# Projections and attention values of a hybrid encoder in one float32 product instead of three float16 products

## The chip, the cores and the metric

The kernel runs on one core of one Trainium2 chip. The metric is the device time of one execution in microseconds (us). Five engines of the core work side by side and meet only at semaphores: TensorE (PE; its weight loads are listed as PEld), VectorE (DVE), ScalarE (ACT), GpSimd (POOL) and SyncE (SP), which here only issues DMAs.

## The reference

Two layers over 512 tokens of width 1024, all in float32. Layer 0 mixes tokens by neighbourhood attention on an 8x64 grid (12 heads of 64), layer 1 by a bidirectional mLSTM (4 heads of 192). Both run 4 heads of attention over 256 memory rows beside the mixer, share one output projection, and end in a mixture of experts (top 1 of 4 groups, top 2 of its 8 experts, SwiGLU).

```python
mem_kv = (mem @ w_mem_kv).reshape(B, N_MEM, 2, MEM_HEADS, MEM_DH)
for layer in range(DEPTH):                       # DEPTH = 2
    if layer % 2 == 0:
        proj = x @ na_w_in[j]                    # 512 x 1024 times 1024 x 2560
        tok = neighbourhood_attention(q, k, v, na_rpb[j])
    else:
        proj = x @ ml_w_in[j]                    # 512 x 1024 times 1024 x 3344
        tok = mlstm_mixer(proj[..., :ML_PROJ], ...)
    mixed = concatenate([tok, memory_attention(q_mem, mem_k, mem_v)], -1)
    x = layer_norm(ALPHA * x + mixed @ w_out[layer], ...)
    x = layer_norm(ALPHA * x + hierarchical_moe(x, ...), ...)
```

## The kernel before

The two layers are written out by hand, engine by engine; each engine's program is a fixed list, and the engines are tied by semaphores. Per layer the stages are: turn `x` (`XT`, 8 tiles of 128x512), projection, attention, in layer 1 the mLSTM, output projection, norm, turn again, routing, the loop over blocks of 32 rows of the experts, and combination with the second norm.

**Projection and output projection.** A weight matrix comes in chunks of 256 columns (1 MB each): 10 in layer 0 (three `v`, three `q`, three `k`, one `m` for the memory queries), 13 in layer 1 (`q`, `k`, `m` with 16 gate columns, `v`, `o`), and 4 for each output projection. SP loads a chunk into one of two staging halves of `AREA` (`load_chunk`). ACT writes `W_SCALE` times the chunk as float16 (`chunk_high_part`), DVE writes what is left as float16 (`chunk_low_part`), both into `RING`. The turned `x` is split the same way by `high_out` (ACT) and `low_out` (DVE). PE then makes three float16 products for every tile of the contraction (`products`, L631): high by high, high by low, low by high. In chunks `q`, `k` and `m` the weights are the stationary operand and 512 tokens move; in `v`, `o` and output chunks 128 tokens are stationary and 256 columns move. Each chunk fills two PSUM banks. Banks go round in an order of jobs (`job_order`), and each job is drained by ACT or DVE.

**Attention.** A unit is one pair of heads over 128 queries and 256 keys: 24 units of neighbourhood attention and 8 of memory attention in layer 0, 8 of memory attention in layer 1. They run as a pipeline of steps; in step s PE makes the scores of unit s (L701, or L695 for memory), turns the probabilities of unit s-2 (L711), and multiplies the turned probabilities of unit s-3 by the values (L729). DVE adds the bias and takes the maximum (L1377, L1380; for memory L1367), ACT takes the exponentials (L1111). The turned probabilities are split like the weights: ACT writes the high part (L1101), DVE the low part (`probs_low`, L1384), and L729 has twelve float16 products a unit. When a group is done, DVE divides by the sums (`heads_out`, L1399), PE turns the result (`mix`, L744), and DVE writes it into `XT` as high part (L1413) and low part (L1416). A few products of constants (`keep_busy`, L576) stand where PE would wait.

**What is float32 already.** The keys and values of the memory (L614, L620), the scores, the routing (L829) and the experts' three products (L886, L908) are float32 products. L886 and L908 read expert weights that SP loads through nine 2 MB slots in `RING` and `XT`.

Of the kernel before, what the change touches and what calls it, by code (L numbers as in the profile page):

```python
# [38 lines left out]
F16 = mybir.dt.float16  # L39
# [48 lines left out]
W_SCALE = 256.0  # L88
X_SCALE = 16.0
XW_SCALE = X_SCALE * W_SCALE  # L90
# [56 lines left out]
def job_order(layer):  # L147
    order = [(("xT", k), "dve") for k in range(KT)]
    if layer == 0:
        order += [(("memT", k), ("act", "dve")[k % 2]) for k in range(4)]  # L150
    for kind, c, _, _ in chunk_list(layer):
# [6 lines left out]
        for s in range(2):  # L158
            drain = ("dve" if kind == "v" else ("act", "dve")[s]) if layer == 0 else "act"
# [20 lines left out]
def encoder(nc, x, mem, w_mem_kv, na_w_in, na_rpb, ml_w_in, ml_conv_w, ml_conv_b, ml_gate_b, ml_norm_g, w_out,  # L180
# [3 lines left out]
    with ctx:  # L184
# [26 lines left out]
        memv = sb("memv", [P, 2, 2, MEM_W], F16)  # L211
# [22 lines left out]
        def ring(off, *dims):  # L234
# [5 lines left out]
            elif len(dims) == 3:  # L240
# [7 lines left out]
        v_win = ring(6144, 2 * NBLK * TOKEN_W).bitcast(F16).rearrange("p (b a f) -> p b a f", b=2 * NBLK, a=2)  # L248
        bias_tab = ring(12288, 3, NA_HEADS, ROWS * KC)
        rpb_tab = ring(21504, NA_HEADS, RPB_RUN)  # L250
        v_nat = ring(24704, TT * TOKEN_W).bitcast(F16).rearrange("p (t a f) -> p t a f", t=TT, a=2)
# [46 lines left out]
        probT = [v.rearrange("p b n -> p (b n)").bitcast(F16).rearrange("p (b a n) -> p b a n", b=2, a=2)  # L298
                 for v in (probT0, probT1)]

        XT16 = XT[:].rearrange("p k t -> p (k t)").bitcast(F16).rearrange("p (a k t) -> p a k t", a=2, k=KT)
# [27 lines left out]
        def chunk_parts(l, n):  # L329

            width = chunks[l][n][3] if n < n_proj[l] else 256
            if n < n_proj[l]:
                at = (27776, 17440)[l] + (2048, CHUNK)[l] * (n % 2)
# [4 lines left out]
        def chunk_staged(l, n):  # L338
            width = chunks[l][n][3] if n < n_proj[l] else 256
            return chunk_buf[n % 2][:, 0:KT * width].rearrange("p (k f) -> p k f", f=width)  # L340
# [9 lines left out]
        def chunk_number(l, n):  # L350

            return n + 1 + (n_proj[0] + 4 if l else 0)
# [19 lines left out]
        chunk_high, chunk_low, t_high = sem("chunk_high"), sem("chunk_low"), sem("t_high")  # L372
# [5 lines left out]
        probsT_high, v_high = sem("probsT_high"), sem("v_high")  # L378
# [65 lines left out]
        def wait_chunk_place(eng, l, n):  # L444

            c = n - n_proj[l]
            if l == 0 and n == 1:
                wait_full(eng, 0, ("memT", 3))
# [5 lines left out]
            elif c == 1:  # L454
                if l == 0:
                    eng.wait_ge(mix_ready[0], last_mix_round(0, len(block_kinds(0)) - 1))
                else:
                    eng.wait_ge(num_full, 16)
            elif c >= 2:
                wait_full(eng, l, ("out", c - 2, 1))  # L460
            elif n >= 2:
                kind, i = chunks[l][n - 2][:2]
                wait_full(eng, l, (kind, i, 1))
# [55 lines left out]
        def routing_views(l):  # L519

            base = chunk_buf[(n_proj[l] + 3) % 2]
# [26 lines left out]
        def ln1_params(l):  # L548

            return chunk_buf[(n_proj[l] + 2) % 2][:, 0:2 * D].rearrange("p (a d) -> p a d", d=D)  # L550
# [13 lines left out]
        def _(pe):  # L564
# [87 lines left out]
            def projection(l):  # L652
                for c, (kind, i, _, width) in enumerate(chunks[l]):
# [4 lines left out]
                    pe.wait_ge(chunk_low, chunk_number(l, c))  # L658
                    w = chunk_parts(l, c)
                    first = width - 256  # L660
                    if first:
                        bank = begin(l, ("gates", 0))
                        for t in range(TT):
                            mm = products(bank[:, 16 * t:16 * t + 16], XT16[:, :, :, t * P:(t + 1) * P], w[:, :, :, 0:16])
                        mm.then_inc(bank_full[l], 1)
                    for s in range(2):
# [3 lines left out]
                        if kind in "qkm":  # L670
                            mm = products(bank, w[:, :, :, first + s * P:first + (s + 1) * P], XT16, x_there)
                        else:
                            for j in range(2):
                                t = 2 * s + j
                                mm = products(bank[:, 256 * j:256 * j + 256], XT16[:, :, :, t * P:(t + 1) * P], w,
# [5 lines left out]
            def attention(l):  # L681
# [33 lines left out]
                def values(n, u):  # L715
# [6 lines left out]
                    for j in range(2):  # L722
                        dst = PS[:, 4 + par, (2 * i + j) * HD:(2 * i + j + 1) * HD]
                        h = 2 * (2 * i + j) + par
                        for kt in range(2):
                            for x, (a, b_) in enumerate(((0, 0), (0, 1), (1, 0))):
                                vals = (memv[:, b_, kt, h * HD:(h + 1) * HD] if is_mem
                                        else v_win[:, 2 * b + kt, b_, h * HD:(h + 1) * HD])
                                mm = nc.tensor.matmul(  # L729
                                    dst, probT[l][:, n % 2, a, (2 * j + kt) * P:(2 * j + kt + 1) * P], vals,  # L730
                                    start=(kt == 0 and x == 0), stop=(kt == 1 and x == 2))
# [77 lines left out]
            def output_projection(l):  # L809
                for c in range(4):  # L810
                    pe.wait_ge(chunk_low, chunk_number(l, n_proj[l] + c))
                    w = chunk_parts(l, n_proj[l] + c)
                    for s in range(2):
                        bank = begin(l, ("out", c, s))
                        for j in range(2):
# [4 lines left out]
                            mm = products(bank[:, 256 * j:256 * j + 256], XT16[:, :, :, t * P:(t + 1) * P], w, there)  # L820
# [138 lines left out]
        def _(sp):  # L959
            def load_chunk(l, n):  # L960
                if n >= 2:
# [1002 lines left out]
```

## Time and profile before

| | |
|---|---|
| median of three runs | 1689.58 us (1686.88 to 1691.39) |
| the profiled execution, own time | 1686.2 us |
| its span, first to last instruction | 1684.3 us |
| granted TensorE clock, mean | 0.935 |
| PE busy | 1328.0 us (79%) |
| DVE busy | 632.8 us (38%) |
| ACT busy | 385.2 us (23%) |
| DMA, mean | 284 GB/s |

The span is a chain of stages with different limits, so the shares of busy time say little by themselves. The two expert loops take 464 us and 487 us of the span. A matmul's listed duration holds the time it needs to run through the array; the spacing of matmuls in a dense stretch is a stretch's length over its count. A float32 product stands in the trace as two matmul records and two weight loads; a float32 transpose as one.

### The profile page before, as it was taken

How to read it: one execution, taken by the hardware profiler on the slowest of the kernel's cores; microseconds unless marked ns; L12 is line 12 of the kernel's file. 1: busy time of each engine (PE TensorE's matmuls, PEld its weight loads, DVE VectorE, ACT ScalarE, POOL GpSimd, SP SyncE). 2: the span in 40 equal slices, each digit the busy share in tenths (PEclk: the TensorE clock that was granted, in tenths of full speed). 3: DMA queues.
4: the chain of work that ended last, by engine and by line, in shares of the span. 5: the costliest groups of instructions: out<-in, count | busy, mean ns of one | idle time of the engine just before them, and what ended most of it. 6: DMA issues, size and time to landing. Idle time of an engine off the chain costs nothing.

```text
span 1684.3 us, 53882 instructions
## 1 busy us (share of the span) xinstructions
PE 1328.0 (79%) x22438; PEld 994.1 (59%) x22439; DVE 632.8 (38%) x1544; ACT 385.2 (23%) x843; POOL 79.5 (5%) x78
## 2 busy tenths in 40 slices
PE   7999988787878766573999999997887766777770
PEld 6646676565657655462448754665775555666560
DVE  2326955521212211114982456646222111111126
ACT  2224623211111111111434332232111111111111
POOL 1310000000000000003100010000000000000005
PEclk9999999899989989997999999998999889899895
DMA  9741047499999999997433200383899999999964
GB/s 308 210 136 30 2 193 308 170 422 426 422 423 421 426 421 423 422 425 255 86 103 100 80 1 1 136 336 130 334 427 423 422 421 424 423 422 422 425 263 153
DMA packets 127938, 478.83 MB, mean 284 GB/s; under 512 B 25681, under 2 KB 71008, under 8 KB 111488
## 3 DMA queue, kind: packets, MB, share of 16 engines
q1 hardware_dynamic: 105648, 450.72, 67.0%
q10 hardware_dynamic: 18624, 14.44, 2.6%
q0 software_dynamic: 3600, 12.74, 2.1%
q8 instruction: 48, 0.79, 0.2%
q14 instruction: 18, 0.15, 0.0%
HBM read 455.96 MB, written 18.77 MB: 282 GB/s over the span
## 4 chain that ended last, share of the span: by engine, by line
PE 39%; DMA 23%; DVE 12%; SPq 10%; ACTq 6%; issue 6%; ACT 3%; POOL 0%; DVEq 0%; POOLq 0%
PE PS L631 19%; SPq L970 9%; DMA RING<-in_moe_w 9%; DMA y_rows<-AREA 7%; PE PS L908 6%; DMA XT<-in_moe_w 6%; ACTq L1300 4%; PE PS L886 3%; PE PS L797 2%; DVE X L1462 1%; PE PS L576 1%; ACT AREA L1297 1%; SPq L973 1%; PE PS L829 1%; PE PS L857 1%
## 5 line engine op out<-in xcount | busy, mean ns | idle before, releaser
L886 PE MATMUL PS<-RING,AREA 128*32 128x128 f32 x12032 | 382.9, 287 | 120.2 <-DMA RING<-in_moe_w 80.1
L886 PEld LDWEIGHTS PS<-RING,AREA 128*32 128x32 f32 x12032 | 357.6, 116 | 159.8 <-issue 156.3
L1864 DVE TENSOR_TENSOR AREA<-PS,AREA 128x128 f32<-128x128 f32 x94 | 27.4, 291 | 670.4 <-ACT AREA L1292 386.1
L631 PE MATMUL PS<-RING,XT 128*128 128x256 f16 (+1 forms) x1728 | 184.9, 269 | 2.3 <-DVE XT L1416 1.0
L631 PEld LDWEIGHTS PS<-RING,XT 128*128 128x128 f16 x1728 | 162.7, 98 | 24.2 <-DVE XT L1350 1.8
L908 PE MATMUL PS<-RING,AREA 128*32 128x256 f32 x2048 | 138.0, 413 | 22.0 <-DMA RING<-in_moe_w 11.2
L631 PE MATMUL PS<-XT,RING 128*128 128x512 f16 x672 | 145.5, 379 | 2.7 <-DVE XT L1350 2.7
L857 PE MATMUL PS<-RING,AREA 128*32 128x256 f16 x3136 | 113.1, 283 | 10.0 <-DVE AREA L1833 4.8
L908 PEld LDWEIGHTS PS<-RING,AREA 128*32 128x32 f32 x2048 | 77.0, 116 | 65.0 <-issue 45.1
L631 PEld LDWEIGHTS PS<-XT,RING 128*128 128x128 f16 x672 | 65.6, 98 | 81.5 <-DVE RING L1356 2.9
L857 PEld LDWEIGHTS PS<-RING,AREA 128*32 128x32 f16 x3136 | 94.2, 101 | 13.0 <-issue 10.9
L897 PE MATMUL PS<-CF,AREA 128*128 128x128 f32 x94 | 30.9, 329 | 81.2 <-DVE AREA L1864 81.0
L1297 ACT ACTIVATE AREA<-PS 128x256 f32<-128x256 f32 x94 | 36.0, 383 | 256.1 <-PE PS L908 165.5
L1356 DVE SCALAR_TENSOR_TENSOR RING<-AREA,RING 128x2048 f16<-128x2048 f32 (+1 forms) x31 | 71.1, 2292 | 53.4 <-ACT RING L1087 50.7
L1283 ACT ACTIVATE AREA<-PS 128x256 f32<-128x256 f32 x98 | 37.5, 383 | 230.6 <-PE PS L865 217.8
L1931 POOL DMA_INDIRECT RING<-y_rows,dest x16 | 16.0, 997 | 1325.5 <-DMA y_rows<-AREA 1321.3
L1087 ACT ACTIVATE RING<-AREA 128x2048 f16<-128x2048 f32 (+1 forms) x31 | 59.4, 1916 | 72.1 <-PE PS L631 55.3
L897 PEld LDWEIGHTS PS<-CF,AREA 128*128 128x128 f32 x94 | 13.5, 143 | 104.3 <-issue 104.3
L908 PE MATMUL PS<-XT,AREA 128*32 128x256 f32 x960 | 62.6, 404 | 13.2 <-DMA XT<-in_moe_w 9.0
L1290 ACT ACTIVATE small<-CF 1x1 f32<-1x1 f32 x94 | 19.0, 202 | 232.6 <-issue 232.2
L576 PE MATMUL PS<-CF 128*128 128x512 f32 (+3 forms) x140 | 64.2, 600 | 0.0
L1290 ACT ACT_TABLE_LOAD x28 | 35.9, 1283 | 103.3 <-issue 103.3
(218 smaller groups left out, 1375.6 us busy)
## 6 DMA issues: line engine op xcount, KB each, us to landing
RING<-in_moe_w SPq DMA_DIRECT2D x172, 2048.0 KB, 30.9
XT<-in_moe_w SPq DMA_DIRECT2D x20, 2048.0 KB, 31.4
AREA<-in_ml_w_in SPq DMA_DIRECT2D x12, 1024.0 KB, 5.2
y_rows<-AREA ACTq DMA_DIRECT2D x376, 32.0 KB, 5.8
AREA<-in_na_w_in SPq DMA_DIRECT2D x10, 1024.0 KB, 9.7
AREA<-in_w_out SPq DMA_DIRECT2D x8, 1024.0 KB, 5.3
y_rows<-RING POOLq DMA_DIRECT2D x8, 512.0 KB, 14.5
RING<-RING SPq DMA_DIRECT2D x16, 192.0 KB, 4.4
```

The costliest lines, as they stand in the source:

```text
L576: nc.tensor.matmul(out, ident, CF[:, 0:out.shape[-1]], start=True, stop=True)
L631: mm = nc.tensor.matmul(out, x[:, a, k, :], w[:, b, k, :], start=(k == 0 and n == 0), stop=(k == KT - 1 and n == 2))
L857: mm = nc.tensor.matmul(PS[CAP * q:CAP * q + CAP, 5, 0:YW], onehot[l][:, t, :], XH[:, t, a, YW * q:YW * q + YW], start=(n == 0), stop=(n = ...
L886: mm = nc.tensor.matmul(PS[CAP * q:CAP * q + CAP, bank, 0:HF], xgT[l][:, k % (KT // GROUPS), k // (KT // GROUPS), :], w[:, k * FE + HF * q ...
L897: mm = nc.tensor.transpose(PS[:, 3, 0:P], h_blk[l], ident)
L908: mm = nc.tensor.matmul(PS[CAP * q:CAP * q + CAP, 4, 0:YW], hT[l][:, CAP * k:CAP * k + CAP], w[:, k * D + YW * q:k * D + YW * q + YW], sta ...
L970: sp.dma_start(w, src).then_inc(w_in[slot], 16)
L1087: nc.scalar.activation(chunk_parts(l, n)[:, 0], chunk_staged(l, n), ACT.Copy, scale=W_SCALE)\
L1290: nc.scalar.activation(warm, ones[0:1, 0:1], ACT.Silu)
L1297: nc.scalar.activation(y_blk[l][q], PS[:, 4, 0:YW], ACT.Copy).then_inc(y_ready[l], 1)
L1300: act.dma_start(y_rows[bass.ds(g * CAP, CAP), YW * h:YW * h + YW], y_blk[l][q][CAP * h:CAP * h + CAP, :])\
L1356: nc.vector.scalar_tensor_tensor(out=chunk_parts(l, n)[:, 1], in0=chunk_staged(l, n), scalar=W_SCALE, in1=chunk_parts(l, n)[:, 0], op0=ALU ...
```

## The change

Projection and output projection take the float32 chunk straight from `AREA` (or, for two output chunks, from `RING`), and `XT` holds the turned `x` in float32. One float32 product takes the place of three float16 products. `chunk_high_part`, `chunk_low_part`, `high_out`, `low_out`, `value_low` and `probs_low` go, and so do all scales. The turned `x` and the turned mLSTM output are drained by ACT and DVE in turns (even tiles and odd tiles). SP loads a chunk once PE has finished the chunk two places before it; earlier it waited for DVE's split of that chunk. The turned probabilities and the values are float32, with four products a unit for twelve. The bias table that GpSimd builds no longer waits for the chunks, and the loads of its source rows stand one chunk earlier in SP's list.

```diff
 def job_order(layer):
-    order = [(("xT", k), "dve") for k in range(KT)]
+    order = [(("xT", k), ("act", "dve")[k % 2]) for k in range(KT)]
...
-        order += [(("hT", i), "dve") for i in range(6)]
+        order += [(("hT", i), ("act", "dve")[i % 2]) for i in range(6)]
...
-        def chunk_parts(l, n):
+        def chunk_at(l, n):
             width = chunks[l][n][3] if n < n_proj[l] else 256
+            c = n - n_proj[l]
+            if c == 0:
+                at = RING[:, (22528, 6144)[l]:]
+            elif c == 3:
+                at = RING[:, 20480:]
+            elif c > 0:
+                at = chunk_buf[(c - 1 + l) % 2]
             else:
-                at = ((22528, 6144)[l], 20480, 22528, 20480)[n - n_proj[l]]
-            return RING[:, at:at + KT * width].bitcast(F16).rearrange("p (a k f) -> p a k f", a=2, k=KT)
+                at = chunk_buf[n % 2]
+            return at[:, 0:KT * width].rearrange("p (k f) -> p k f", f=width)
...
         def wait_chunk_place(eng, l, n):
+            def used(m):
+                kind, i = chunks[l][m][:2]
+                wait_full(eng, l, (kind, i, 1))
...
-            if l == 0 and n == 1:
-                wait_full(eng, 0, ("memT", 3))
...
-            elif c == 1:
+            elif c in (1, 2):
+                used(n_proj[l] - 3 + c)
+            elif c == 3:
                 if l == 0:
-                    eng.wait_ge(mix_ready[0], last_mix_round(0, len(block_kinds(0)) - 1))
+                    eng.wait_ge(max_ready[0], len([u for u in units[0] if not u[3]]))
...
             def products(out, x, w, before=None):
                 for k in range(KT):
                     if before:
                         before(k)
-                    for n, (a, b) in enumerate(((0, 0), (0, 1), (1, 0))):
-                        mm = nc.tensor.matmul(out, x[:, a, k, :], w[:, b, k, :], start=(k == 0 and n == 0),
-                                              stop=(k == KT - 1 and n == 2))
+                    mm = nc.tensor.matmul(out, x[:, k, :], w[:, k, :], start=(k == 0), stop=(k == KT - 1))
...
                         for kt in range(2):
-                            for x, (a, b_) in enumerate(((0, 0), (0, 1), (1, 0))):
...
+                            mm = nc.tensor.matmul(dst, probT[l][:, n % 2, (2 * j + kt) * P:(2 * j + kt + 1) * P], vals,
+                                                  start=(kt == 0), stop=(kt == 1))
...
             def load_chunk(l, n):
-                if n >= 2:
-                    sp.wait_ge(chunk_low, chunk_number(l, n - 2))
-                sp.dma_start(chunk_staged(l, n), chunk_source(l, n)).then_inc(chunk_in[l][n % 2], 16)
+                wait_chunk_place(sp, l, n)
...
-                    if at(2):
-                        probs_low(l, s - 2)
...
                 for dst, src in pieces:
-                    ins = nc.vector.tensor_copy(dst[:, 0], src)
-                link(ins)
-                for dst, src in pieces:
-                    ins = nc.vector.scalar_tensor_tensor(out=dst[:, 1], in0=src, scalar=1.0, in1=dst[:, 0],
-                                                         op0=ALU.mult, op1=ALU.subtract)
+                    ins = nc.vector.tensor_copy(dst, src)
...
-                    if h % 6 == 0:
-                        pool.wait_ge(chunk_low, chunk_number(0, 2 + 2 * v + h // 6))
```

On PE at the start of layer 0, before (L592 turns `x`, L603 turns the memory, L631 are the products, L614 and L620 the memory's keys and values):

```order
L592 MATMUL PS<-CF,X 128x128 x32
L603 MATMUL PS<-CF,RING 128x128 x16
L631 MATMUL PS<-RING,XT 128x256 x96
L614 MATMUL PS<-RING 128x256 x16
L620 MATMUL PS<-RING 128x256 x16
L631 MATMUL PS<-RING,XT 128x256 x192
L631 MATMUL PS<-XT,RING 128x512 x336
```

The same place on PE after the change:

```order
L591 MATMUL PS<-CF,X 128x128 x32
L602 MATMUL PS<-CF,RING 128x128 x16
L629 MATMUL PS<-AREA,XT 128x256 x32
L613 MATMUL PS<-RING 128x256 x16
L619 MATMUL PS<-RING 128x256 x16
L629 MATMUL PS<-AREA,XT 128x256 x64
L629 MATMUL PS<-XT,AREA 128x512 x112
```

The order stays, each stretch of products has a third of the instructions, and the weights come from `AREA`.

On PE in the steady part of layer 0's attention, before (scores, turn, values, mix, scores):

```order
L701 MATMUL PS<-RING 128x256 x2
L711 MATMUL PS<-CF,RING 128x128 x4
L729 MATMUL PS<-RING 128x64 x12
L744 MATMUL PS<-CF,RING 128x128 x3
L701 MATMUL PS<-RING 128x256 x2
```

The same place on PE after the change:

```order
L698 MATMUL PS<-RING 128x256 x2
L708 MATMUL PS<-CF,RING 128x128 x4
L725 MATMUL PS<-RING 128x64 x4
L739 MATMUL PS<-CF,RING 128x128 x3
L698 MATMUL PS<-RING 128x256 x2
```

Only the values' row differs: four products for twelve.

On DVE in the same part of attention, before (bias, maximum, low part of the probabilities, and the two halves of the mix):

```order
L1377 SCALAR_TENSOR_TENSOR RING<-PS,RING 128x512
L1380 TENSOR_REDUCE mneg<-RING 128x2
L1384 SCALAR_TENSOR_TENSOR RING<-PS,RING 128x512
L1413 CAST XT<-PS 128x8x16 x3
L1416 SCALAR_TENSOR_TENSOR XT<-PS,XT 128x8x16 x3
L1377 SCALAR_TENSOR_TENSOR RING<-PS,RING 128x512
```

The same place on DVE after the change:

```order
L1312 SCALAR_TENSOR_TENSOR RING<-PS,RING 128x512
L1315 TENSOR_REDUCE mneg<-RING 128x2
L1341 COPY XT<-PS 128x8x16 x3
L1312 SCALAR_TENSOR_TENSOR RING<-PS,RING 128x512
L1315 TENSOR_REDUCE mneg<-RING 128x2
```

The low parts of probabilities and mix are gone, and the cast has become a copy of float32.

## Rows read from the trace of the kernel before

**Rows 1.** Page, busy time: us (share of the span) xinstructions
```profile
PE 1328.0 (79%) x22438; PEld 994.1 (59%) x22439; DVE 632.8 (38%) x1544; ACT 385.2 (23%) x843; POOL 79.5 (5%) x78
```

**Rows 2.** Stretches by stage: length, busy of each engine, PEclk, DMA share, GB/s
```profile
45.00:138.00 93.00, 93.00 (x527) 51.33 (x525) 25.94 (x19) 23.78 (x21) 22.92 (x36) 1.00 0.50 146
138.00:228.00 90.00, 81.28 (x721) 59.58 (x720) 81.03 (x186) 51.71 (x161) 0.00 (x0) 0.98 0.04 13
318.00:782.00 464.00, 339.34 (x8813) 277.30 (x8813) 91.57 (x320) 71.53 (x197) 4.74 (x5) 0.94 0.99 408
953.00:985.00 32.00, 30.86 (x213) 19.26 (x212) 17.94 (x48) 14.42 (x43) 0.00 (x0) 1.00 0.00 1
```

**Rows 3.** The chain of waits in order of time: start us, us, what
```profile
31.02 6.91 PE PS L614 x32
44.84 93.48 PE PS L631 x528
...
138.32 1.72 PE PS L576 x4
...
814.06 106.53 PE PS L631 x720
...
921.47 20.96 PE PS L631 x192
```

**Rows 4.** Timeline of PE in layer 1's chunk m: start us, us, what
```profile
876.21 2.56 PE L631 MATMUL PS<-RING,XT 128*128 128x16 f16 x96
```

**Rows 5.** Timeline of PE and PEld in layer 0's attention, 182 to 187 us
```profile
182.34 0.74 PEld L744 LDWEIGHTS PS<-CF,RING 128*128 128x128 f32 x6 [0.48 <-issue]
182.37 0.91 PE L744 MATMUL PS<-CF,RING 128*128 128x128 f32 x6 [0.39 <-DVE XT L1416]
...
183.20 1.13 PE L701 MATMUL PS<-RING 64*128 64x256 f32 x4
...
184.26 0.66 PE L711 MATMUL PS<-CF,RING 128*128 128x128 f32 x4
...
184.75 0.51 PE L729 MATMUL PS<-RING 128*128 128x64 f16 x12
...
185.19 1.13 PE L701 MATMUL PS<-RING 64*128 64x256 f32 x4
```

**Rows 6.** Groups of attention, shapes apart: busy us, mean ns
```profile
L1384 DVE SCALAR_TENSOR_TENSOR RING<-PS,RING 128x512 f16<-128x512 f32 x40 | 27.3, 684 | 7.7 <-ACT RING L1101 7.6
L1111 ACT ACTIVATE RING<-RING,mneg 128x256 f32<-128x256 f32 x48 | 24.0, 501 | 23.6 <-DVE mneg L1380 23.6
L1101 ACT ACTIVATE RING<-PS 128x512 f16<-128x512 f32 x40 | 23.6, 589 | 15.7 <-PE PS L711 15.5
L1380 DVE TENSOR_REDUCE mneg<-RING 128x2 f32<-128x512 f32 x24 | 16.5, 686 | 0.8
L1377 DVE SCALAR_TENSOR_TENSOR RING<-PS,RING 128x512 f32<-128x512 f32 x24 | 16.3, 681 | 1.1 <-PE PS L701 1.1
L1416 DVE SCALAR_TENSOR_TENSOR XT<-PS,XT 128x128 f16<-128x128 f32 x24 | 5.5, 284 | 0.3
```

**Rows 7.** Timeline where layer 1's projection starts
```profile
810.24 1.09 PE L592 MATMUL PS<-CF,X 128*128 128x128 f32 x8
811.09 2.23 DVE L1356 SCALAR_TENSOR_TENSOR RING<-AREA,RING 128x2048 f16<-128x2048 f32 x1
```

**Rows 8.** Timeline where layer 1's output projection starts
```profile
1070.32 2.61 PE L805 MATMUL PS<-CF,RING 128*128 128x128 f32 x18 [1.28 <-DVE RING L1629]
1073.05 3.68 DVE L1350 SCALAR_TENSOR_TENSOR XT<-PS,XT 128x512 f16<-128x512 f32 x6 [1.05 <-ACT XT L1082]
1076.78 5.25 PEld L631 LDWEIGHTS PS<-RING,XT 128*128 128x128 f16 x49 [0.38 <-DVE XT L1350]
```

**Rows 9.** Timeline where layer 0's output projection starts
```profile
227.52 4.70 PE L631 MATMUL PS<-RING,XT 128*128 128x256 f16 x22 [0.98 <-DVE XT L1416]
```

**Rows 10.** Page, DMA issues: KB each, us to landing
```profile
AREA<-in_na_w_in SPq DMA_DIRECT2D x10, 1024.0 KB, 9.7
```

More of the change, by code:

```diff
@@ L158, in job_order @@
         for s in range(2):
-            drain = ("dve" if kind == "v" else ("act", "dve")[s]) if layer == 0 else "act"
+            drain = ("act", "dve")[s] if layer == 0 else "act"
             order.append(((kind, c, s), drain))
@@ L348, in chunk_source, with wait_chunk_in @@
             return w_out[l].rearrange("(k p) f -> p k f", p=P)[:, :, 256 * c:256 * c + 256]
-        def chunk_number(l, n):
-            return n + 1 + (n_proj[0] + 4 if l else 0)
+        def wait_chunk_in(eng, l, n):
+            if n < n_proj[l]:
+                eng.wait_ge(chunk_in[l][n % 2], 16 * (n // 2 + 1))
+            else:
+                eng.wait_ge(w_out_in[n - n_proj[l]], 16 * (l + 1))
         msum = sb("msum", [P, 40, 2])
@@ L548, in ln1_params @@
         def ln1_params(l):
[L550 removed]
+            return chunk_buf[l][:, 0:2 * D].rearrange("p (a d) -> p a d", d=D)
         def settle(eng):
@@ L670, in projection @@
                         if kind in "qkm":
-                            mm = products(bank, w[:, :, :, first + s * P:first + (s + 1) * P], XT16, x_there)
+                            mm = products(bank, w[:, :, first + s * P:first + (s + 1) * P], XT, x_there)
                         else:
@@ L1008, in _ @@
                         load_chunk(l, n)
-                    if l == 0 and n == 2:
+                    if l == 0 and n == 1:
                         sp.wait_ge(pads_in, 48)
@@ L1118, in _ @@
             for l in range(DEPTH):
-                if l == 1:
-                    chunk_high_part(1, 0)
-                for k in range(KT):
-                    high_out(l, ("xT", k), k)
+                for k in range(0, KT, 2):
+                    drain(l, ("xT", k), XT[:, k, :])
                 if l == 0:
-                    chunk_high_part(0, 0)
                     for k2 in (0, 2):
@@ L1236, in _ @@
                             ins.then_inc(h_normed, 1)
-                    for i in range(6):
-                        high_out(1, ("hT", i), i)
-                    chunk_high_part(1, n_proj[1] + 1)
-                if l == 0:
-                    chunk_high_part(0, n_proj[0] + 1)
-                for c in (2, 3):
-                    chunk_high_part(l, n_proj[l] + c)
-                act.wait_ge(chunk_low, chunk_number(l, n_proj[l] + 2))
+                    for i in range(0, 6, 2):
+                        drain(1, ("hT", i), XT[:, i, :])
+                wait_full(act, l, ("out", 1, 1))
                 params = ln1_params(l)
@@ L1629, in mlstm @@
                     nc.vector.tensor_tensor(H[:, t, :], H[:, t, :], o_gate[:, t, :], ALU.mult).then_inc(h_ready, 1)
-                for i in range(6):
-                    low_out(1, ("hT", i), i)
-                chunk_low_part(1, n_proj[1] + 1)
+                for i in range(1, 6, 2):
+                    drain(1, ("hT", i), XT[:, i, :])
             def routing(l, x_low_part):
@@ L1724, in _ @@
                     nc.vector.memset(g_fo, 0.0).then_inc(gates_set, 1)
-                if l == 1:
-                    chunk_low_part(1, 0)
-                for k in range(KT):
-                    low_out(l, ("xT", k), k)
+                for k in range(1, KT, 2):
+                    drain(l, ("xT", k), XT[:, k, :])
                 if l == 0:
-                    chunk_low_part(0, 0)
                     for k2 in (1, 3):
```

177 lines of the change are left out of this document (49 added, 128 removed).

## The prediction

> **What bounds the kernel now.** I first read the busy times: PE has the largest share, 1328.0 us of the span [rows 1]. That share mixes stages, so I read the stretches next. In the projection of layer 0 PE is busy 93.00 us of 93 at clock 1.00, with DVE at 26 us and ACT at 24 us [rows 2]: this stage is PE's. In the expert loop the DMA share is 0.99 at 408 GB/s [rows 2]: that stage belongs to the stream of weights, and the change leaves it alone. In the attention of layer 0 PE and DVE are both at 81 us of 90 [rows 2], so there it has to be worked out which is last. The chain of waits then shows that in both layers nothing interrupts the projections: it stays on the products of L631 for 93.48 us and 528 matmuls, and for 106.53 us and 720 matmuls [rows 3].
>
> The stages follow one another, and an expert loop starts when its routing is done. So what a stage before it gains or loses goes into the time as it is.
>
> **The products: what one costs in each form.** Chunks v, o and output have 4 token tiles x 8 contraction tiles x 3 = 96 float16 matmuls of 256 columns. The stretch at 921.47 us is exactly two such chunks, 20.96 us for 192, so 0.1092 us each and 10.48 us a chunk [rows 3]. The 528 matmuls are two v chunks (192) and seven chunks of 48 matmuls with 512 columns; (93.48 - 20.96) / 336 = 0.2158 us each, so 10.36 us a chunk [rows 3].
>
> The memory's keys are the same product in float32: 16 instructions of 256 columns stand as 32 records in 6.91 us, 0.216 us a record, 0.432 us an instruction [rows 3]. That is within 1% of four times the float16 spacing of 0.1092. Products of 512 columns in float32 are in the trace too: two instructions, four records in 1.72 us, 0.430 us a record [rows 3]. So a v, o or output chunk becomes 32 instructions, 64 records x 0.216 = 13.82 us (+3.34), and a q, k or m chunk 16 instructions, 32 records x 0.430 = 13.76 us (+3.40). Four times one beats neither three times one: the change takes fewer instructions and more array time.
>
> The Trainium skill says the same of the array ("FP8 and Floating Point Precision", TensorE Precision Notes: true float32 takes four passes, high and low of both sides with each other), and this trace agrees with its 0.432 against 0.109 us. Another place of the skill would give another time, and is a rival below.
>
> Sum of the chunks: layer 0, 3 x 3.34 + 7 x 3.40 = 33.8. Layer 1, 6 x 3.34 + 7 x 3.40 = 43.8. Two output projections, 8 x 3.34 = 26.7. Together **+104.3 us**.
>
> **The gate columns.** Before, 96 matmuls of 16 columns took 2.56 us [rows 4]. After there are 64 records, each with its own load of 128 float32 columns. No row has float32 weights of this size before so few columns. The nearest is the mix: the loads of six records, 128 float32 columns each, take 0.74 us together, 0.123 each with the last one's whole length in it, and the columns of one such record are half of 0.216, 0.108 us [rows 3, 5]. Lower bound: a record goes at the float16 spacing of 2.56 / 96 = 0.027, so 64 x 0.027 = 1.7 us. Upper bound: 0.145 a record, from the mix and what follows it, (183.20 - 182.37) / 6 = 0.14 [rows 5]. I take 0.107, a little under the mix's 0.123, since the mix is the row with the same load: 6.8 us, **+4.3** (bounds -0.9 and +6.7).
>
> **Attention.** Before, one unit on PE is scores 1.06 (183.20 to 184.26), turn 0.49 (to 184.75) and values 0.44 (to 185.19), 1.99 us, and a round of mix 0.83 to 0.86 [rows 5]. Of this only the values change: twelve float16 matmuls of 64 columns become four instructions, eight records. Their own columns need about 0.053 us a record (half of 128 columns' 0.107), their loads about 0.107 as above. If the loads hide, values stay at 0.43 (+0.0); with 0.107 they are 0.91 (+0.47); with 0.145, 1.16 (+0.72). I take +0.47: a load is twice as long as the columns that should hide it.
>
> DVE loses L1384, 0.684 us a unit, of the 2.05 it has in L1377, L1380 and L1384, and L1416 with 3 x 0.284 a round [rows 6]. ACT keeps its copy, 0.589, and its exponentials [rows 6]; it is busy 51.7 us over the 32 units, 1.6 a unit [rows 2]. So DVE keeps 1.37 a unit and its share of groups and mix, which stays under 2, ACT too, and PE at 1.99 + 0.47 = 2.46 a unit is the last.
>
> Layer 0 by PE's list after the change: a first filler 1.72, scores 32 x 1.06 = 33.9, turns 32 x 0.49 = 15.7, values 32 x 0.91 = 29.1, two more fillers 3.8, eight rounds of mix of 0.85 and three of 0.57, 8.5: 92.7 us. The same list before is 77.7, while the stage took 227.52 - 138.32 = 89.2 us [rows 3, 9]; so PE stood 11.5 us, about half of it waiting for DVE in the steady part and half in the tail. I leave 4 for a tail whose links are shorter by L1384. 96.7 - 89.2 = **+7.5** (bounds -5, loads hidden; +15, at 0.145). So DVE's relief buys nothing here: PE, which was second, takes its place.
>
> Layer 1 has 8 units and PE busy 30.86 of 32 us [rows 2]: 8 x 0.47 = 3.8, less what PE waited for L1384: **+3** (bounds -1, +6).
>
> **What the removed splits held up.** Beside the projections, the attention and the mLSTM the chunks' splits were covered by PE's work and were worth nothing. Where the cover was missing:
> - Start of layer 1: turns end at about 811.2 us, but DVE first has a chunk's low part for 2.23 us, and the first product is at 814.06 [rows 3, 7]. After, ACT and DVE copy a tile each at once, 0.6 to 0.7 us for two tiles, and PE asks for one tile every 0.86 us. **-3.0**.
> - Start of layer 1's output projection: PE turns the last tiles from 1070.32, then come six low parts in a row, 3.68 us from 1073.05, with PE held until 1076.78 [rows 8]. After, three copies on each of two engines, done at about 1074.5, PE having done five tiles meanwhile in either version. **-2.6**.
> - The last L1416 before 227.52 [rows 9] is 0.4 us and is in the tail above.
>
> **Loads.** SP now waits for PE instead of DVE, so a chunk has one chunk's time to land: 13.8 us, against 9.7 us median from issue to landing in layer 0 [rows 10] while rebuilt tables and the values' windows share the engines. Cover is thin but enough; I cost it at nothing. If one landed at 16, PE would stand 2 us for it. GpSimd's table comes earlier and nobody waits for it.
>
> **Sum.** 104.3 + 4.3 + 7.5 + 3 - 3.0 - 2.6 = +113.5 us. The profiled execution's own time is 1686.2 us (its span 1684.3), so 1686.2 + 113.5 = 1799.7. The median of the runs shown is 3.4 us above that execution, so I say **1803 us** against that median, 6.7% slower.
>
> **Rivals.**
> - *A float32 product takes two passes.* If one took twice a float16 product's time, every chunk would cost 32 x 0.218 = 7.0 us for 10.4, 31 x -3.4 = -106 us, and attention would return to DVE's and ACT's bound: about 1575 us, the other side. The point that decides is the spacing of one instruction of 256 columns: below 3 x 0.109 = 0.33 us the change pays. Against it stands the 0.432 of L614 [rows 3]: its two records are each twice a float16 product. 2 in 100. A table of the Trainium skill ("Perfetto Trace Analysis", Engine Utilization) halves the output rate for float32 in its low/high form, which would be this case; the trace does not bear it out.
> - *Float32 weight loads are not hidden and cost more than I took.* At 0.145 us a record for values and gates: attention +15 and +6, gates +6.7, so 1803 + 7.5 + 3 + 2.4 = 1816 us; with a turned tail of waits on top, 1820. For it: weight loads of the mix are as long as its columns [rows 5]. Against: DVE's and ACT's slack. 10 in 100.
> - *Double buffering is too shallow.* If chunks of layer 0 landed after 16 us instead of 9.7 [rows 10], eight of them would each hold PE 2 us, +16: 1819 us. It needs a landing above 13.8. Against: half of these loads ran beside 4 MB of zero stores and other traffic, which will be over sooner. 5 in 100.
> - *Loads hide and reliefs are larger.* Values at no cost (-12 us for both layers), gates at the lower bound (-5): 1786 us, or further if something else was held up by the splits. 7 in 100.
>
> **How the numbers follow.** The forecast, 1788 to 1818, has 76 in 100, and the cases beside it overlap its ends. The range 1788 to 1818 takes the unknown loads from hidden to 0.145 and leaves out about 2 in 10. A difference of 0.3%, 5 us, is about what a measurement of this kernel can tell. Every case but the two-pass one is over 80 us slower: faster 0.02, the same 0.01, slower 0.97.
>
> **What the profile after would show.** Projections without a gap, at 0.216 us a record with 256 columns and 0.430 with 512, at clock 1.00; the projection of layer 0 ends near 172 us. Attention of layer 0 of 95 to 99 us with PE at over 90% and DVE near 50 us. The values' eight records at 0.9 us a unit. Expert loops of 464 and 487 us as before. Wrong would be: PE waiting for `AREA` loads, a spacing other than 0.43 an instruction, a clock below 1.00 in the projections, or expert loops that change length.

## The result and the profile after

| | before | after |
|---|---|---|
| median of three runs | 1689.58 us (1686.88 to 1691.39) | 1807.6 us (1801.8 to 1807.79) |
| profiled execution, own time | 1686.2 us | 1807.79 us |
| its span | 1684.3 us | 1805.9 us |
| granted TensorE clock, mean | 0.935 | 0.934 |

The ratio is 1.0689, interval 1.0650 to 1.0729: the changed kernel is 118 us slower. The forecast was 1803 us, 1788 to 1818.

The busy times of the changed kernel answer to [rows 1]; then the page's two costliest groups of products and the loads of layer 0's chunks, as in [rows 10]:

```profile
PE 1462.2 (81%) x21478; PEld 1091.2 (60%) x21479; DVE 525.5 (29%) x1427; ACT 321.5 (18%) x797; POOL 79.1 (4%) x78
...
L629 PE MATMUL PS<-XT,AREA 128*128 128x512 f32 x448 | 195.4, 598 | 0.0
L629 PE MATMUL PS<-AREA,XT 128*128 128x256 f32 (+1 forms) x896 | 192.2, 376 | 0.0
...
AREA<-in_na_w_in SPq DMA_DIRECT2D x10, 1024.0 KB, 6.0
```

PE has 960 fewer records and 134 us more work; DVE lost 107 us and ACT 64 us, and the time went up all the same. A chunk lands in 6.0 us (the median of ten) where PE gives it 13.8.

The chain of waits after, against [rows 3] (start us, us, what; L629 was L631, L575 was L576):

```profile
19.28 13.81 PE PS L629 x64
...
46.91 123.76 PE PS L629 x352
170.67 1.72 PE PS L575 x4
...
264.62 57.15 PE PS L629 x256
...
862.19 151.57 PE PS L629 x480
1014.63 27.63 PE PS L629 x128
1042.90 14.01 PE PS L629 x64
1056.91 1.72 PE PS L575 x4
...
1178.85 55.51 PE PS L629 x256
```

A chunk of 64 records takes 13.81 us, two take 27.63, so 0.216 us a record. The 352 records are two v chunks and seven chunks of 512 columns: (123.76 - 27.63) / 224 = 0.429 us. The chain shows no wait inside a projection. But one row doesn't fit: the 480 records of layer 1 (seven chunks of 32, the gates' 64, three v chunks of 64) took 151.57 us, where 7 x 13.76 + 3 x 13.82 + 6.8 for the gates would be 144.6.

Setting the starts of the stages beside each other gives where the 121.6 us of span went:

| stage | before | after | change | forecast |
|---|---|---|---|---|
| up to the first product | 20.55 | 19.28 | -1.3 | 0 |
| projection, layer 0 | 117.77 | 151.39 | +33.6 | +33.8 |
| attention, layer 0 | 89.20 | 93.95 | +4.8 | +7.5 |
| output projection, layer 0 | 44.23 | 57.15 | +12.9 | +13.4 |
| routing and expert loop, layer 0 | 511.02 | 511.85 | +0.8 | 0 |
| combination to layer 1's first product | 31.29 | 28.57 | -2.7 | -3.0 |
| projection with gates, layer 1 | 139.6 | 194.72 | +55.1 | +48.1 |
| attention, layer 1 | 33.82 | 36.24 | +2.4 | +3 |
| mLSTM | 82.85 | 82.85 | 0 | 0 |
| output projection, layer 1 | 46.93 | 58.36 | +11.4 | +10.8 |
| routing, expert loop, end, layer 1 | 567.05 | 571.5 | +4.5 | 0 |

Two rows miss by more than 3 us: layer 1's projection by 7, and the last stage by 4.5. The timeline of PE after, where [rows 4] stood (start us, us, what):

```profile
924.50 20.33 PE L629 MATMUL PS<-XT,AREA 128*128 128x512 f32 x47
944.67 11.38 PE L629 MATMUL PS<-AREA,XT 128*128 128x16 f32 x64
955.89 16.43 PE L629 MATMUL PS<-XT,AREA 128*128 128x512 f32 x32
```

The stretches of after that cover it, with the attention of layer 0 first (length, busy of PE, PEld, DVE, ACT, POOL, PEclk, DMA share, GB/s):

```profile
170.67:264.62 93.95, 92.52 (x589) 73.94 (x588) 55.84 (x125) 52.38 (x160) 0.00 (x0) 1.00 0.09 25
933.00:943.00 10.00, 10.00 (x25) 4.42 (x24) 5.97 (x9) 1.11 (x2) 0.00 (x0) 1.00 0.29 101
943.00:948.00 5.00, 5.00 (x33) 4.04 (x31) 2.33 (x4) 1.12 (x2) 0.00 (x0) 0.92 0.39 111
948.00:960.00 12.00, 12.00 (x43) 9.71 (x44) 1.90 (x6) 0.00 (x0) 0.00 (x0) 0.50 0.13 43
960.00:965.00 5.00, 5.00 (x12) 2.19 (x11) 0.00 (x0) 0.00 (x0) 0.00 (x0) 0.92 0.00 0
```

PE is busy in every microsecond and yet its granted clock goes from 1.00 (2.4 GHz) to 0.50 (1.2 GHz) while the gates' records run, and comes back during the next chunk. Gates cost 955.89 - 944.67 = 11.22 us for 2.56, and the next chunk 16.27 (to 972.16) for 13.76.

The timeline of PE in the steady attention, against [rows 5] (L698 are the scores, L708 the turn, L725 the values):

```profile
205.85 1.13 PE L698 MATMUL PS<-RING 64*128 64x256 f32 x4
206.91 0.66 PE L708 MATMUL PS<-CF,RING 128*128 128x128 f32 x4
207.40 1.00 PE L725 MATMUL PS<-RING 128*128 128x64 f32 x8
208.34 1.13 PE L698 MATMUL PS<-RING 64*128 64x256 f32 x4
```

Values take 208.34 - 207.40 = 0.94 us for 0.44, scores and turn are as before, and over the stage PE is busy 92.52 of 93.95 us while DVE fell from 81 to 55.84.

### The profile page after: what moved, and what is told of

Same layout as the page of the kernel before. It is cut to its first block, busy times and chain, and to the rows that moved or that the text cites. A ratio compares the mean times of both kernels' runs of the same rounds, so it can differ in the third digit from the quotient of the medians.

```text
span 1805.9 us, 51769 instructions
## 1 busy us (share of the span) xinstructions
PE 1462.2 (81%) x21478; PEld 1091.2 (60%) x21479; DVE 525.5 (29%) x1427; ACT 321.5 (18%) x797; POOL 79.1 (4%) x78
## 4 chain that ended last, share of the span: by engine, by line
PE 49%; DMA 20%; SPq 10%; DVE 7%; ACTq 6%; issue 5%; ACT 2%; POOL 1%; DVEq 0%; POOLq 0%
PE PS L629 25%; DMA RING<-in_moe_w 9%; SPq L965 9%; DMA y_rows<-AREA 6%; PE PS L903 6%; PE PS L881 4%; ACTq L1257 4%; DMA XT<-in_moe_w 3%; PE PS L725 2%; PE PS L792 2%; PE PS L698 1%; PE PS L575 1%; PE PS L708 1%; DVE X L1384 1%; PE PS L852 1%
## 5 line engine op out<-in xcount | busy, mean ns | idle before, releaser
L1766 DVE TENSOR_TENSOR AREA<-PS,AREA 128x128 f32<-128x128 f32 x94 | 27.4, 292 | 677.3 <-ACT AREA L1249 381.6
L629 PE MATMUL PS<-XT,AREA 128*128 128x512 f32 x448 | 195.4, 598 | 0.0
L629 PE MATMUL PS<-AREA,XT 128*128 128x256 f32 (+1 forms) x896 | 192.2, 376 | 0.0
L629 PEld LDWEIGHTS PS<-AREA,XT 128*128 128x128 f32 x896 | 169.3, 197 | 22.3 <-issue 1.0
L629 PEld LDWEIGHTS PS<-XT,AREA 128*128 128x128 f32 x448 | 85.9, 192 | 107.5 <-issue 106.7
L903 PE MATMUL PS<-XT,AREA 128*32 128x256 f32 x960 | 67.6, 427 | 14.9 <-DMA XT<-in_moe_w 10.8
L892 PEld LDWEIGHTS PS<-CF,AREA 128*128 128x128 f32 x94 | 13.4, 142 | 107.1 <-issue 107.1
L575 PE MATMUL PS<-CF 128*128 128x512 f32 (+3 forms) x140 | 64.9, 605 | 0.0
L903 PEld LDWEIGHTS PS<-XT,AREA 128*32 128x32 f32 x960 | 36.6, 119 | 36.7 <-issue 27.5
L629 PE MATMUL PS<-RING,XT 128*128 128x256 f32 x256 | 57.7, 387 | 0.8 <-DVE XT L1341 0.5
L629 PEld LDWEIGHTS PS<-RING,XT 128*128 128x128 f32 x256 | 49.6, 195 | 8.1 <-DVE XT L1341 0.7
```

Source lines behind the costliest of these rows:

```text
L575: nc.tensor.matmul(out, ident, CF[:, 0:out.shape[-1]], start=True, stop=True)
L629: mm = nc.tensor.matmul(out, x[:, k, :], w[:, k, :], start=(k == 0), stop=(k == KT - 1))
L892: mm = nc.tensor.transpose(PS[:, 3, 0:P], h_blk[l], ident)
L903: mm = nc.tensor.matmul(PS[CAP * q:CAP * q + CAP, 4, 0:YW], hT[l][:, CAP * k:CAP * k + CAP], w[:, k * D + YW * q:k * D + YW * q + YW], sta ...
```

## The experiments

Each ratio is to the kernel before, run beside the experiment on the same chip. The experiments ran on two chips, so two experiments are best compared by their ratios.

**The changed kernel once more.** No edit.

> The changed kernel itself once more, as the measure for the runs beside it. In its first trace the granted clock fell to 1.2 GHz at 947 us, inside the 64 records of the gate columns, and came back at 961 us, inside the next chunk. Theory G (the gate columns with their float32 loads leave the array little to do, and the clock falls for it): the gate records take about 11 us again and the first bank of chunk m loses 2 to 3 us. Rival (it was a chance of that one execution): the gates take about 7 us and the clock stays at 1.00. The second expert loop took 4.5 us more than before; if that is scatter of the loop, this run lies elsewhere, by up to 5 us. Time 1.065 to 1.073 of the kernel before.

1804.42 us (1802.57 to 1809.51), ratio 1.0699 (1.0678 to 1.0719). Its timeline of PE at the gates:

```profile
944.74 9.04 PE L629 MATMUL PS<-AREA,XT 128*128 128x16 f32 x64
```

Attention of layer 0 is again 93.95 us (171.92 to 265.87). The clock fell again at the gates, to 0.50 from about 950 to 956.5 us, and the stretch of 480 records took 148.27 us. So the fall repeats, its length varies. Two stretches inside these 64 records, ahead of the fall and behind it (length, busy of PE, PEclk, DMA share, GB/s):

```profile
946.00:948.00 2.00, 2.00 (x20) 1.00 0.92 272
...
950.00:952.00 2.00, 2.00 (x11) 0.50 0.00 0
```

At clock 1.00 twenty records touch two microseconds, at 0.50 eleven: the small records become slow only once the clock is halved.

**128 columns for the gates.**

```diff
-mm = products(bank[:, 16 * t:16 * t + 16], XT[:, :, t * P:(t + 1) * P], w[:, :, 0:16])
+mm = products(bank[:, P * t:P * t + P], XT[:, :, t * P:(t + 1) * P], w[:, :, 0:P])
```

The drain picks the first 16 columns of each product, so the result is the same.

> The changed kernel with 128 moving columns in place of 16 in the gate products (the chunk's first 128, of which 16 are used): as many records and as many weight loads, eight times the columns. Theory G: the array has work under every load, the clock stays at 2.4 GHz, and the 64 records take 64 x 0.11 = 7.0 us for 11.2, the chunk behind them loses nothing: 6 to 7 us faster than the changed kernel. Rival L (a float32 load of this tile costs 0.175 us whatever moves): no change, 11 us. Rival C (columns cost what they cost): slower.

1801.24 us (1797.29 to 1802.07), ratio 1.0666 (1.0646 to 1.0686). Its timeline and a stretch of it there:

```profile
943.93 7.31 PE L629 MATMUL PS<-AREA,XT 128*128 128x128 f32 x64
```
```profile
948.00:960.00 12.00, 12.00 (x50) 7.07 (x50) 1.19 (x5) 0.60 (x1) 0.00 (x0) 1.00 0.05 16
```

Eight times the columns take less time: 7.14 us (951.07 - 943.93) for 11.2 and 8.9, because the clock stays at 1.00. The 480 records took 144.96 us, 3.3 and 6.6 us less than in the two profiles of the changed kernel. A record of 128 columns is 0.112 us at clock 1.00; those of 16 columns averaged 0.175 in the first profile. That excludes both rivals on record, a load that costs 0.175 us whatever moves and columns that cost what they cost. The median is 3.2 us below the changed kernel's second one, where 6 to 7 were expected, and the two intervals overlap, so the verdict rests on the traces and on the second pair below.

**Gates between the products of chunk m.**

```diff
+for t, kk in (next(gate_order), next(gate_order)):
+    mm = nc.tensor.matmul(gate_bank[:, 16 * t:16 * t + 16], XT[:, kk, t * P:(t + 1) * P],
+                          w[:, kk, 0:16], start=(kk == 0), stop=(kk == KT - 1))
```

> The changed kernel with the gate products set between the products of chunk m, two of 16 columns ahead of each of 512. Theory G, and loads hidden behind the 512 columns: the gates cost their columns and little more, 1 to 3 us, no drop of the clock, 8 to 10 us faster than the changed kernel. Rival: each small product still shows its two loads (0.22 us, 32 of them, 7 us): 5 to 7 us faster, all of it from the clock.

1799.13 us (1797.17 to 1802.86), ratio 1.0655 (1.0637 to 1.0672). Its chain shows one of the sixteen repeats:

```profile
948.64 0.35 PE PS L665 x4
948.99 0.95 PE PS L669 x2
```

Four small records and two long ones take 1.30 us; two long ones alone take 0.86. Gates and chunk m are 948.48 to 969.36, 20.88 us, against 7.14 + 13.76 = 20.90 in the kernel with 128 columns. So a small record costs about 0.11 us even between long ones. That this is its load, which the long products don't hide, is the likely reading; no run separates it. The clock is 1.00 throughout. The expectation that the loads hide (a gain of 8 to 10 us) failed, and the rival came true: 5.3 us below the changed kernel's second median, all of it from the clock. In the traces two different edits that keep the clock up gain the same.

**The removed work put back beside the projections.** Beside 21 of the 23 projection chunks ACT and DVE again do a cast and a difference of 2048 columns, from `XT` into unused room, and PE doesn't wait for them.

```diff
+nc.scalar.activation(spare_parts(l)[:, 0], spare_source(), ACT.Copy, scale=256.0).then_inc(spare_high, 1)
...
+nc.vector.scalar_tensor_tensor(out=spare_parts(l)[:, 1], in0=spare_source(), scalar=256.0,
+                               in1=spare_parts(l)[:, 0], op0=ALU.mult, op1=ALU.subtract)
```

> The changed kernel with the removed work of the splits put back beside the projections: for 21 of the 23 projection chunks ACT makes a float16 copy of 2048 elements and DVE the difference, at their old places, into memory nobody reads (about 40 us of ACT and 48 us of DVE). The products stay as they are, so nothing waits for it but what stands behind it on ACT and DVE. Theory of the prediction (beside PE's work the splits were worth nothing): within 1 us of the changed kernel. Rival (the removal of some 90 us of vector work paid back part of the products' cost): 5 us slower or more.

1806.11 us (1804.67 to 1808.36), ratio 1.0700 (1.0681 to 1.0719), against 1.0699 without it. Its busy times:

```profile
PE 1461.6 (81%) x21478; PEld 1090.3 (60%) x21479; DVE 577.6 (32%) x1448; ACT 359.3 (20%) x818; POOL 81.1 (4%) x78
```

DVE and ACT are busy 52 and 37 us more than in the changed kernel's second profile, for nothing measurable. What the change took off these engines beside the projections was free already. The output projections' share of the split work wasn't put back.

**The kernel before once more.** No edit.

> The kernel before once more, for a second trace of its expert loops. In five traces of changed kernels the way from the end of the output projection to the first combination of layer 0 took 511.3 to 513.7 us, and the same way in layer 1 to the end of the span 569.4 to 571.5; the one trace of before has 511.0 and 567.1. Scatter of the loops: this trace lies within or near the ranges of the others, 512 and 569. Rival (the change slows the loops by 1 to 4 us each): 511 and 567 again. The time is that of the kernel before.

1688.35 us, ratio 1.0002 (0.9991 to 1.0013). Attention of layer 0 took 88.68 us (138.51 to 227.19). Its chain, from the routing's product to the first gather of each loop:

```profile
279.04 7.04 PE PS L829 x16
...
775.35 5.16 DMA RING<-y_rows,dest
...
1123.44 7.04 PE PS L829 x16
...
1646.91 5.09 DMA RING<-y_rows,dest
```

That is 496.3 and 523.5 us. The same two rows in the changed kernel:

```profile
330.16 7.04 PE PS L824 x16
...
828.31 5.21 DMA RING<-y_rows,dest
...
1242.74 7.04 PE PS L824 x16
...
1770.11 5.22 DMA RING<-y_rows,dest
```

498.2 and 527.4 us. Read in all twelve profiles, the first is 495.3 to 497.4 in the five kernels with float16 projections and 497.6 to 500.0 in the seven with float32 ones (means 496.5 and 498.6), the second 522.4 to 523.9 and 524.9 to 527.4 (means 523.1 and 525.8). The ranges don't overlap, though in the first loop only 0.2 us lie between them. So the expectation of mere scatter failed, and some 5 us lie in loops that the change doesn't touch, in every kernel with float32 projections.

**Only the attention in float32.** Projections in three float16 products as before, mix still split; probabilities and values in one float32 product.

```diff
-for x, (a, b_) in enumerate(((0, 0), (0, 1), (1, 0))):
+mm = nc.tensor.matmul(dst, probT[l][:, n % 2, (2 * j + kt) * P:(2 * j + kt + 1) * P], vals,
+                      start=(kt == 0), stop=(kt == 1))
```

> The kernel before with the attention's part of the change alone: probabilities, values and memory values in float32, one product, no low parts of probabilities and values; projections as before, in three float16 products. Theory of the prediction, with the values' price as the trace after has it (0.49 us a unit): attention of layer 0 94 us for 89, of layer 1 36 for 34, so 6 to 8 us slower than before, 1694 us. Rival (DVE was the bound of attention and its relief is a gain that only the float32 mix or a busier PE hid): faster than before by 3 us or more.

1694.55 us (1693.43 to 1695.16), ratio 1.0036 (1.0023 to 1.0050).

**Only the projections in float32.** The attention's probabilities and values keep their two float16 parts; the mix is copied once, in float32, since `XT` is float32.

```diff
-mm = nc.tensor.matmul(out, x[:, a, k, :], w[:, b, k, :], start=(k == 0 and n == 0),
+mm = nc.tensor.matmul(out, x[:, k, :], w[:, k, :], start=(k == 0), stop=(k == KT - 1))
```

> The changed kernel with the attention's values back in float16, two parts and three products (ACT high, DVE low, as before), projections and the copies of the mix in float32 as after. PE has 1.99 us a unit again and DVE 2.05 and its groups, but no second half of the mix: a block of six units about 13.8 us on either, for 15.5 before and 16.5 after. So attention of layer 0 84 to 87 us for 94, of layer 1 34 for 36: 9 to 12 us faster than the changed kernel, 1793 us. If the two parts of the change were simply additive (attention as long as before), it is 7 us faster, 1797.

1792.34 us (1788.46 to 1794.54), ratio 1.0611 (1.0594 to 1.0628). Layer 0's attention, as one stretch each of the kernel with float32 attention alone and, below it, of the one with float32 projections alone:

```profile
138.79:233.97 95.18, 92.65 (x589) 73.97 (x587) 64.35 (x154) 52.72 (x160) 0.00 (x0) 1.00 0.04 12
```
```profile
171.52:254.98 83.46, 78.68 (x717) 58.46 (x716) 72.49 (x157) 50.99 (x160) 0.00 (x0) 1.00 0.10 29
```

These are [rows 2]'s stage in two more kernels. With the split mix, float32 values cost 95.18 - 88.68 = 6.5 us; without it they cost 93.95 - 83.46 = 10.5. Dropping the mix's low part saves 5.2 us while DVE is last (88.68 to 83.46) and only 1.2 once PE is last (95.18 to 93.95). The parts alone add up to 6.4 + 104.2 = 110.6 us by the runs' times, and the whole is 117.4. Of these 6.8 us, 10.5 - 6.5 = 4.0 lie in this stage: here the parts don't add, because the one part's gain needs the engine that the other part loads. The rest is within the scatter of the runs.

**ACT makes the mix's high part, behind the exponentials.** The kernel before, with L1413's three casts moved from DVE to ACT.

```diff
+for u, r in mix_rounds(at):
+    act.wait_ge(mix_full[l], mix_number(l, u, r))
+    for dst, src in mix_pieces(l, u, r):
+        ins = nc.scalar.activation(dst[:, 0], src, ACT.Copy)
+    ins.then_inc(mix_high[l], 1)
```

> The kernel before with one thing moved: the high part of the mix (a cast out of PSUM, three of 0.28 us a round) goes from DVE to ACT, which has 38 us to spare in this attention. If DVE is the bound of layer 0's attention, a block falls from 15.5 to 14.2 us, three to four times, and the memory's units gain 0.4 us a group: 4 to 6 us faster than before, 1682 us. If PE and the waits between the engines are as near to the bound as DVE, 0 to 2 us. Slower only if ACT's place in its own list (behind the exponentials) holds up the mix.

1691.13 us (1688.53 to 1696.61), ratio 1.0023 (1.0012 to 1.0034): slower, where faster was expected. Its timeline of DVE (L1393 and L1421 are L1377 and L1416 of before), of ACT (L1127 is the cast) and of PE, and two stretches of it:

```profile
184.76 0.68 DVE L1393 SCALAR_TENSOR_TENSOR RING<-PS,RING 128x512 f32<-128x512 f32 x1
...
187.87 0.69 DVE L1421 SCALAR_TENSOR_TENSOR XT<-PS,XT 128x128 f16<-128x128 f32 x3 [1.11 <-ACT XT L1127]
188.47 0.68 DVE L1393 SCALAR_TENSOR_TENSOR RING<-PS,RING 128x512 f32<-128x512 f32 x1
```
```profile
186.25 0.51 ACT L1121 ACTIVATE RING<-RING,mneg 128x256 f32<-128x256 f32 x1 [1.64 <-DVE mneg L1396]
...
187.25 0.58 ACT L1127 ACTIVATE XT<-PS 128x128 f16<-128x128 f32 x3
```
```profile
190.53 0.52 PE L739 MATMUL PS<-RING 128*128 128x64 f16 x12 [1.00 <-DVE RING L1400]
...
193.88 2.07 PE L711 MATMUL PS<-RING 64*128 64x256 f32 x4
```
```profile
186.00:198.00 12.00, 10.56 (x81) 7.73 (x82) 9.55 (x19) 7.28 (x25) 0.00 (x0) 0.79 0.01 2
198.00:210.00 12.00, 12.00 (x93) 9.21 (x93) 8.41 (x21) 6.75 (x26) 0.00 (x0) 0.78 0.01 1
```

DVE lost work and still waits: ACT's cast waits behind the exponentials, which wait for DVE's own maximum, and then DVE waits 1.11 us for the cast. PE in turn waits for DVE, and after such waits its clock is down for part of the two stretches (scores take 2.07 us for 1.13). The attention took 94.44 us (139.48 to 233.92) for 88.68. This was the case that the expectation had named as the only one in which the kernel gets slower.

**The same, ahead of the exponentials.** The same lines, now between ACT's copy of the turned probabilities and its exponentials.

> The kernel before, with the three casts of the high part of the mix on ACT as in actmix, but placed ahead of the exponentials of the same step instead of behind them. Whole computation kept. In actmix DVE stood 1.11 us a round of mix waiting for ACT's cast (L1127), which stood behind the exponentials, and these behind DVE's own maximum: the moved work was off DVE, but still in its chain. Theory (DVE is the bound of the attention before, and 0.6 us a round can be taken from it): here ACT idles 1.6 us ahead of the exponentials and the mix's products are done by then, so the cast lies in that gap; DVE's round of mix falls from 3.2 us to about 2.6, layer 0's attention from 88.7 to 84 to 86 us, the time to 3 to 5 us below the kernel before (ratio 0.997 to 0.998), clock 1.00 throughout the attention. Rival 1 (the attention is bound by its chain of links and not by DVE's work): the length stays at 88 to 89 us, ratio 1.000. Rival 2 (ACT's cast of the mix now holds the copy of the turned probabilities or the exponentials, with a wait for PE's mix): 92 to 95 us as in actmix, ratio 1.002 or more.

1684.43 us (1682.09 to 1689.47), ratio 0.9977 (0.9964 to 0.9989): the fastest kernel of this study, 0.23% below the kernel before. Its timeline of DVE, then of ACT:

```profile
180.29 0.68 DVE L1393 SCALAR_TENSOR_TENSOR RING<-PS,RING 128x512 f32<-128x512 f32 x1
...
182.29 0.69 DVE L1421 SCALAR_TENSOR_TENSOR XT<-PS,XT 128x128 f16<-128x128 f32 x3
182.89 0.68 DVE L1393 SCALAR_TENSOR_TENSOR RING<-PS,RING 128x512 f32<-128x512 f32 x1
```
```profile
181.64 0.61 ACT L1116 ACTIVATE XT<-PS 128x128 f16<-128x128 f32 x3 [0.50 <-PE PS L754]
```

In the kernel before the same round stands between these two rows:

```profile
182.14 0.68 DVE L1377 SCALAR_TENSOR_TENSOR RING<-PS,RING 128x512 f32<-128x512 f32 x1
...
185.36 0.68 DVE L1377 SCALAR_TENSOR_TENSOR RING<-PS,RING 128x512 f32<-128x512 f32 x1
```

A round of mix on DVE is 182.89 - 180.29 = 2.60 us without a gap, against 188.47 - 184.76 = 3.71 in the kernel above and 3.22 before. The attention took 84.6 us (138.55 to 223.18), 4.1 less than before. Eight rounds lose 5.0 us of DVE and the stage 4.1: DVE is the engine that ends the attention there, and most of what is taken off it comes back.

**128 columns for the gates, with float32 projections alone.** The edit of the gates above, in the kernel with only the projections in float32.

> proj_f32 (projections and output projections in one float32 product, attention's probabilities and values in float16 parts as before), with 128 instead of 16 columns in the products of the gates, the first 16 of which are used; the rest of the product is extra work that nobody reads. In proj_f32 the 64 records of the gates took 11.12 us and the granted clock was 0.50 from 938 to about 951 us, through the first third of the next chunk. Theory (the few columns are what the clock answers to): the gates take 7.1 us, the clock stays at 1.00, and with the next chunk whole the time falls by 5 to 7 us against proj_f32, to 1785 to 1788 us. Rival (the fall of the clock has another cause, as the state of the chip at that moment, and g128's gain was only part chance): gates 7 to 11 us, with a clock of 0.50 somewhere in the two chunks around them, and 0 to 3 us of gain.

1784.93 us (1781.54 to 1790.65), ratio 1.0571 (1.0546 to 1.0597), against 1792.34 and 1.0611. Its timeline of PE, below the one of the kernel that it started from:

```profile
934.97 11.12 PE L631 MATMUL PS<-AREA,XT 128*128 128x16 f32 x64
```
```profile
934.22 7.31 PE L631 MATMUL PS<-AREA,XT 128*128 128x128 f32 x64
```

The clock is 1.00 from 915 to 970 us, and the 480 records took 144.96 us for 151.57, 6.6 us less. The times differ by 7.4 us on two chips, the ratios by 0.0040, which is 6.8 us; the intervals overlap by a hair. The rival, a fall of the clock by chance, wanted 0 to 3 us and a clock of 0.50 somewhere, and has neither.

## Why the prediction was right, and where it was not

- **Chunks, +104.3.** Right in mechanism and size: 0.216 us a record of 256 columns and 0.429 of 512, no gaps, layer 0's projection +33.6 for +33.8. Only layer 1's chunk m is off, by the clock below. The Trainium skill's four passes for true float32 ("FP8 and Floating Point Precision", TensorE Precision Notes) agree with the other 30 chunks. The rival of two passes, about 1575 us, is excluded by the same spacings. The Trainium skill's halved output rate for float32 in its low/high form ("Perfetto Trace Analysis", Engine Utilization), read as the price of a whole product, doesn't agree with any chunk of these traces.
- **Gates, +4.3. The step that failed.** It took 0.107 us a record at clock 1.00. At that clock the price holds: a record of 128 columns takes 0.112, the small ones pass at the same rate ahead of the fall (twenty in 2 us in either kernel), and the term would have been 7.1 - 2.6 = +4.6. But with 64 records of 16 columns the clock goes down to 0.50, and in the first profile the term was +8.7 in the gates and +2.5 in the next chunk, +11.2 for +4.3. My upper bound of +6.7 was a bound on loads and didn't have the clock in it; I had written "clock 1.00 in the projections", and named a lower one as a sign of being wrong. The two kernels with 128 columns and the one with the gates mixed in show it.
- **Attention, +7.5 and +3.** Right in mechanism: PE takes DVE's place, as the 92.52 us of 93.95 show. The values' 0.94 us a unit was forecast at 0.91. The total was +4.8, since PE stood 1.4 us in the whole stage where I had left 4, a term that no row gave (the 11.5 us that PE was said to stand before the change are 8.7 by [rows 2], 90 - 81.28). So the stage took 93.95 us where 95 to 99 were named, and DVE was busy 55.84 where I had said near 50. "DVE's relief buys nothing here" holds for the mix's low part within 1.2 us in the changed kernel; with the values still split it buys 5.2.
- **Starts, -3.0 and -2.6.** Right: -2.7, and about -2 (the stage's +11.4 less the four chunks' +13.4).
- **Loads, 0.** Right: 6.0 us to land. Double buffering is deep enough.
- **Loops, 0.** Missed by about 5 us over both; loops that change length were a named sign of being wrong. In the first blocks of layer 1's loop PE waited 6.5 us for DVE's L1766 in the changed kernel and 3.2 us for its counterpart before, and the third round of weight loads was asked for at 85.1 us behind the routing's product instead of 81.9. The second profiles of both kernels have 5.6 and 3.3 us. Why DVE is later there isn't settled; no experiment was aimed at it. The split work taken away beside the projections isn't the cause, as with it put back the loops are as long (500.0 and 526.0).

The time of 1807.6 us lies within the range. In the profiles the change is +121.6 us where the sum had +113.5: gates +7.0, loops +5.3, both attentions -3.3, the start of layer 0 -1.3, the rest and rounding +0.4. Against the medians the miss is only 4.6 us, because the forecast had added 3.4 us for the distance of the median from the profiled run, and after the change there is none (1807.79 and 1807.6). Part of the nearness is luck: misses of both signs, and this 3.4. The low end was also set too high by the prediction's own bounds: loads hidden (-5, -1 and -0.9 for +7.5, +3 and +4.3) make 1781 us and not 1786.

## What to carry to other kernels

Fewer instructions aren't less work: here three float16 products of 256 columns cost 3 x 0.109 = 0.33 us, one float32 product 0.432, so the split pays where PE is last and ACT and DVE have time for the parts. Price each stage by the engine that is last after the change, not before it; two edits whose gains lie on different engines of one stage don't add. When work moves to another engine, read what stands ahead of it in that engine's list: the same three casts cost 0.2% behind the exponentials and gained 0.2% ahead of them.

## What was new of the hardware

- PE's granted clock fell from 1.00 to 0.50 with PE busy all the time, in every profile with 64 float32 records of 16 columns in a row (four of four; the gates took 11.2, 8.9, 10.3 and 11.0 us). It stayed at 1.00 in the two with 128 columns (7.14 us) and in the one with the small records two by two between products of 512 columns. In [rows 4] 96 float16 records of 16 columns passed in 2.56 us, and the clock of the kernel before was 1.00 there (875 to 880 us). Why the clock falls isn't shown, only with which records it does.
- A float32 record of 16 columns costs about 0.11 us even between long products, as much as one of 128 columns (0.112 us), both at clock 1.00.
